# Attention scores: the low part of the queries against 64 rows of high keys, for two key chunks on the two halves of the array

**Trace summary.** One profiled execution on the slowest core, in us unless ns is written; L12 is line 12 of the kernel. 1 busy time (PEld: TensorE's weight loads), 2 busy tenths in 40 slices (PEclk: granted clock), 3 DMA queues, 4 the chain that ended last, 5 costly groups with the idle time before them and its releaser, 6 DMA issues.

```text
span 2033.3 us, 28027 instructions
## 1 busy us (share of the span) xinstructions
PE 1856.9 (91%) x8691; PEld 1462.4 (72%) x8691; DVE 1614.0 (79%) x2070; ACT 1303.5 (64%) x1921; POOL 290.0 (14%) x294
## 2 busy tenths in 40 slices
PE   6998869899899889719999999999999999999996
PEld 3776647666666666517888888888888888888884
DVE  5777547766766767487989998999899989998996
ACT  4444347666766766416777777777777777777774
POOL 0233221110111111101101100110011001110113
PEclk8999879999999999958999999999999999999998
DMA  8556480210110120039999999999999999999996
GB/s 353 172 151 170 109 228 28 63 41 22 62 44 28 52 62 10 31 120 365 396 394 390 376 377 402 389 381 370 405 386 384 368 404 386 373 384 398 380 379 245
DMA packets 108034, 512.28 MB, mean 252 GB/s; under 512 B 12064, under 2 KB 36040, under 8 KB 57296
## 3 DMA queue, kind: packets, MB, share of 16 engines
q1 hardware_dynamic: 101792, 489.11, 63.7%
q0 software_dynamic: 4752, 17.30, 3.2%
q10 hardware_dynamic: 1440, 5.24, 0.7%
HBM read 481.71 MB, written 27.28 MB: 250 GB/s over the span
## 4 chain that ended last, share of the span: by engine, by line
PE 54%; DVE 2%; DMA 1%; issue 0%; ACT 0%; POOL 0%
PE banks L1599 34%; PE banks L1624 17%; PE banks L1611 1%; PE banks L1580 1%; DVE topi L1458 1%; DVE top L1456 1%; DVE cand L1459 1%; DMA xe<-h_scratch,icol 0%; DVE raw L1554 0%; DMA out<-raw 0%; DVE ysc L1518 0%; DVE ysc L1561 0%; ACT d_hi L1421 0%; POOL out L1381 0%; DVE x_lo L1484 0%
## 5 line engine op out<-in xcount | busy, mean ns | idle before, releaser
L1490 DVE TENSOR_TENSOR w_lo<-raw,w_hi 128x2048 fp32r<-128x2048 f32 x256 | 574.8, 2287 | 67.9 <-ACT w_hi L1399 67.9
L1399 ACT ACTIVATE w_hi<-raw 128x2048 fp32r<-128x2048 f32 x256 | 470.8, 1919 | 10.5 <-DMA raw<-in_w_exp 10.4
L1599 PE MATMUL banks<-w_hi,x_hi 128*128 128x512 f32 x1024 | 406.2, 397 | 1.4 <-DVE x_lo L1484 1.4
L1599 PE MATMUL banks<-w_hi,x_lo 128*128 128x512 f32 x1024 | 400.6, 391 | 0.0
L1599 PE MATMUL banks<-w_lo,x_hi 128*128 128x512 f32 x1024 | 400.1, 391 | 0.0
L1498 DVE TENSOR_TENSOR d_lo<-raw,d_hi 128x1024 fp32r<-128x1024 f32 x256 | 296.2, 1218 | 1.5 <-ACT d_hi L1421 1.4
L1421 ACT ACTIVATE d_hi<-raw 128x1024 fp32r<-128x1024 f32 x256 | 258.1, 1060 | 38.5 <-DMA raw<-in_w_exp 24.7
L1058 DVE TENSOR_TENSOR ptl<-banks,pth 128x384 fp32r<-128x384 f32 x320 | 176.6, 555 | 66.8 <-ACT pth L995 61.5
L995 ACT ACTIVATE pth<-banks 128x384 fp32r<-128x384 f32 x320 | 156.9, 490 | 109.3 <-PE banks L1168 101.1
L1599 PEld LDWEIGHTS banks<-w_hi,x_lo 128*128 128x128 f32 x1024 | 192.9, 188 | 40.7
L1599 PEld LDWEIGHTS banks<-w_hi,x_hi 128*128 128x128 f32 x1024 | 193.2, 189 | 39.7 <-DVE x_lo L1484 1.8
(11 more groups left out here) (213 smaller groups left out, 2768.4 us busy)
## 6 DMA issues: line engine op xcount, KB each, us to landing
raw<-in_w_exp SPq DMA_DIRECT2D x384, 1024.0 KB, 8.0
a_ring<-in_w_mod SPq DMA_DIRECT2D x32, 512.0 KB, 5.0
qt<-q_scratch SPq DMA_DIRECT2D x64, 192.0 KB, 3.6
a_slot<-in_w_mod SPq DMA_DIRECT2D x8, 1024.0 KB, 12.0
a_w_raw<-in_w_in SPq DMA_DIRECT2D x3, 2048.0 KB, 30.2
q_scratch<-a_qst SPq DMA_DIRECT2D x16, 384.0 KB, 3.9
a_xt<-in_x ACTq DMA_DIRECT2D x8, 512.0 KB, 6.1
xr<-in_x SPq DMA_DIRECT2D x8, 512.0 KB, 4.0
```

Source lines behind the costliest of these rows:

```text
L1399: act.activation(w_hi[which][c][:, :], raw[which][c][:, :], ACT.Copy).then_inc(s["hi_done"], 1)
L1490: dve.tensor_tensor(w_lo[which][c][:, :], raw[which][c][:, :], w_hi[which][c][:, :].bitcast(F32), ALU.subtract).then_inc(s["lo_done"], 1)
L1599: i = pe.matmul(psum[:, 2 * (j % 2) + which, :], x_[par][:, k, :], w_, start=(k == 0 and w_ is hi and x_ is x_hi), stop=(k == KD - 1 and x ...
```

**Starting point.**

- time, median of 3 (lowest, highest): 2033.14 us (2031.74, 2034.86)
- the profiled execution's own time: 2035.89 us
- its span in the trace: 2033.3 us
- mean granted clock of TensorE: 0.964
- busy: PE, PEld, DVE, ACT, POOL: 91%, 72%, 79%, 64%, 14%
- matmuls L1152 (all forms, x288): 144.1 us, mean 500 ns
- maxima L1049 (all forms, x288): 170.8 us, mean 594 ns
- exponentials L979 (all forms, x288): 177.0 us, mean 615 ns

**Reference program.**

```python
HEAD_DIM = 64; N_Q_HEADS = 12; N_KV_HEADS = 4; SEQ = 1024; CTX_LEN = 256

def gqa_block(qi, k_all, v_all):
    s = jnp.einsum('bqkgd,bskd->bkgqs', qi, k_all).astype(jnp.float32) * (HEAD_DIM ** -0.5)
    p = jax.nn.softmax(s, axis=-1).astype(v_all.dtype)
    return jnp.einsum('bkgqs,bskd->bqkgd', p, v_all)

# in reference():
    attn_x = latent_attention(qx, kx, vx, kc, vc)     # 8 query tiles of 128 against 1024 + 256 keys
    four_x = fourier_mix(fx, w_four[l])
    x = x + g1 * (jnp.concatenate([four_x, attn_x], axis=-1) @ w_out[l])
    x = x + g2 * expert_choice_ffn(...)               # 16 experts
    return rms_norm(x, final_norm_g)
```

**Change tried.** The first and the second chunk no longer get the product of the low query part with all 128 rows of the key (high and low), but with the 64 rows of the high part alone; the product of the two low parts is left out of these two chunks and stays in the third. The first chunk's product takes partitions 0 to 63 of `qt` and `ks`, the second's partitions 64 to 127 of `qt` and of `kx`, a copy of the second chunk's high keys that a DMA of 512 KB puts on those partitions, in the SBUF of `f_tok` after its last use. Both are issued one behind the other in step 1, so that the first chunk's scores are complete one step later, and VectorE takes the maxima of the first two chunks together in step 1.

```diff
@@ build
+        f_at = nc.sbuf_base
         f_tok = sb("f_tok", [P, TL, FW], F32, K)
+        kx = nc.alloc_sbuf_tensor_at("kx", [P, NKV, UC], F32R, offset=f_at)
@@ nc_phase_a, block.sync, for n in range(TS + 2)
                 if n >= 2:
                     store(n - 2)
+                if n == TL + 1:
+
+                    sp.wait_ge(s["pm_done"], 2)
+                    sp.wait_ge(s["k_out"], 64 * TL)
+                    sp.dma_start(kx[HD:P, :, :].bitcast(F32), ks[0:HD, :, UC:2 * UC].bitcast(F32)).then_inc(s["kx_in"], 16)
                 if n < TL:
                     load(4 * n + 3)
             sp.wait_ge(s["row_out"], 16 * TL)
             sp.wait_ge(s["q_out"], 32 * TL)
             sp.wait_ge(s["k_out"], 64 * TS)
+            sp.wait_ge(s["kx_in"], 16)
@@ nc_phase_b, block.vector
                     for c in range(NCH + 1):
-                        if cur and c < NCH:
-                            lo, hi = CH[c]
-                            dve.wait_ge(s["s_done"], NS * t + NCH * i + c + 1)
-                            ins = dve.tensor_reduce(mx[:, i, c:c + 1], psum[:, (NCH * i + c) % 4, 0:hi - lo], AX, ALU.max)
+                        for j in ((), (0, 1), (2,), ())[c] if cur else ():
+                            lo, hi = CH[j]
+                            dve.wait_ge(s["s_done"], NS * t + NCH * i + j + 1)
+                            ins = dve.tensor_reduce(mx[:, i, j:j + 1], psum[:, (NCH * i + j) % 4, 0:hi - lo], AX, ALU.max)
                         if cur and c == NCH - 1:
                             chain(ins)
@@ nc_phase_b, block.tensor
                             o = psum[:, n % 4, 0:hi - lo]
                             pe.matmul(o, qt[:, i, 0, :], ks[:, i // 3, lo:hi], start=True, stop=False)
-                            pe.matmul(o, qt[:, i, 1, :], ks[:, i // 3, lo:hi], start=False, stop=True).then_inc(s["s_done"], 1)
+                            if c == 1:
+
+                                pe.matmul(psum[:, (n - 1) % 4, :], qt[0:HD, i, 1, :], ks[0:HD, i // 3, 0:UC], start=False, stop=True).then_inc(s["s_done"], 1)
+                                pe.matmul(o, qt[HD:P, i, 1, :], kx[HD:P, i // 3, :], start=False, stop=True).then_inc(s["s_done"], 1)
+                            elif c == 2:
+                                pe.matmul(o, qt[:, i, 1, :], ks[:, i // 3, lo:hi], start=False, stop=True).then_inc(s["s_done"], 1)
```

More of the change, by code:

```diff
@@ L127, in build @@
         vs = sb("vs", [P, TS, NKV, 2, HD], F32R, K)
+        f_at = nc.sbuf_base
         f_tok = sb("f_tok", [P, TL, FW], F32, K)
-        unit_in, y_t = nc_phase_a(nc, sem, a, psum, ident, ones, eps_c, ks, vs, f_tok, q_d, mod_d, x_d, ctx_d, w_mod, w_in)
+        kx = nc.alloc_sbuf_tensor_at("kx", [P, NKV, UC], F32R, offset=f_at)
+        unit_in, y_t = nc_phase_a(nc, sem, a, psum, ident, ones, eps_c, ks, vs, f_tok, kx, q_d, mod_d, x_d, ctx_d, w_mod, w_in)
         sb("y_hold", [P, 2 * N + 16], F32, K)
@@ L133, in build @@
         cand = ctx.enter_context(nc.sbuf_tensor("cand", [EH, N // 2], F32, side="right"))
-        nc_phase_b(nc, ctx, sem, sb, a, K, psum, ident, ones, rows, aff, cand, eps_c, ks, vs, y_t,
+        nc_phase_b(nc, ctx, sem, sb, a, K, psum, ident, ones, rows, aff, cand, eps_c, ks, kx, vs, y_t,
                    q_d, mod_d, h2_d, acc_d, x_d)
@@ L143, in after, with nc_phase_a @@
         eng.wait_ge(sem_, v)
-def nc_phase_a(nc, sem, a, psum, ident, ones, eps_c, ks, vs, f_tok, q_d, mod_d, x_d, ctx_d, w_mod, w_in):
+def nc_phase_a(nc, sem, a, psum, ident, ones, eps_c, ks, vs, f_tok, kx, q_d, mod_d, x_d, ctx_d, w_mod, w_in):
     KB = 1024
@@ L199, in nc_phase_a @@
         "pj0", "pj1", "pj2", "ev0", "ev1", "ev2", "sq_done", "v_done", "g_done", "ss16_done", "eps_done", "rstd16_done", "rope_done",
-        "qt_done", "qhi_done", "qlo_done", "q_out", "k_out", "mod_used", "row_mm", "row_ev", "row_out", "first_used",
+        "qt_done", "qhi_done", "qlo_done", "q_out", "k_out", "kx_in", "mod_used", "row_mm", "row_ev", "row_out", "first_used",
         "dve_order", "pool_order", "wf_zero", "chan_in", "wf_in", "pm_done", "ab_mm", "ab_done", "g_mm", "gt_done", "mid_done", "y_mm", "y_done")}
@@ L773, in nc_phase_a, with nc_phase_b @@
     return unit_in, y_t
-def nc_phase_b(nc, ctx, sem, sb, a, K, psum, ident, ones, rows, aff, cand, eps_c, ks, vs, y_t,
+def nc_phase_b(nc, ctx, sem, sb, a, K, psum, ident, ones, rows, aff, cand, eps_c, ks, kx, vs, y_t,
                q_d, mod_d, h2_d, acc_d, x_d):
```

**Forecast.** In phase B TensorE is busiest, about 63 of each 70 us, but partly set by a loop through maxima, nb and first exponential. Terms 12 + 1 - 3 - 2 = +8 us give 2040 us, range 2018 to 2056.

**Effect.** The edit cost 2.1% of the run time.

| | before | after |
|---|---|---|
| time, median of 4 (lowest, highest) | 2032.44 us (2030.83, 2034.86) | 2074.77 us (2073.1, 2076.36) |
| the profiled execution's own time | 2035.89 us | 2076.36 us |
| its span in the trace | 2033.3 us | 2074.4 us |
| mean granted clock of TensorE | 0.964 | 0.962 |
| starts of the first and the last score matmul of phase B | 266.3, 828.3 us | 265.5, 868.1 us |

The ratio is 1.0207, with a 95% interval of 1.0192 to 1.0221; that is 42 us. From the first score matmul to the last one phase B has become 602.6 us long, from 562.0 us: some 40.5 us more. Phase B starts no later (the copy of the keys is hidden), and what follows the last score matmul takes 1206.3 us, against 1205.0.

A forecast was written before the change was run, and what follows sets the result against it.

The forecast's parts named there:

- The failed step: Phase B, VectorE: first chunk's maximum, 0.685 us, now precedes nb; where VectorE was not behind, nb and exponential up to 0.6 us later.
- four to six plain slots of a tile: Phase B: each loses 0.3 to 0.4 us net, some 1.5 us a tile, 12 us in eight tiles.
- slots with a flush: Phase B: the extra value products hide the later nb and exponential there; no loss counted.
- 0.23 us off TensorE per head: Phase B: one 512-column matmul less per head if the half-array pair runs together; 96 heads make 22 us.
- a gain of 3 us for the slots 4 and 5: A tile's two projection slots, where TensorE has long work: the saved matmul surely pays, 14 slots, about 3 us.
- The copy of the keys: Phase A: the 512 KB key copy is hidden or costs 1 us; the sum books 1 us.
- A few other slots that gain: Phase B: a few slots besides the projection slots gain, 2 us in all.
- The strongest way to the other side: Phase B: TensorE sets most slots' pace, VectorE already late; some 15 of 22 us kept, 2018 us; faster got 0.32.

**Why the prediction was wrong: right direction, a fifth of the size.**

**The main cause is the place of the first chunk's maximum on VectorE.** In the kernel before, this maximum (0.69 us) stood ahead of the first `ptl` of a slot and ran while ScalarE was still making the `pth` that this `ptl` needs. In the changed kernel it stands behind that `ptl`, in one piece of 1.27 to 1.29 us with the second maximum. VectorE's idle time for `pth` went from 39.4 to 81.5 us in the 480 us from 340 to 820 us. With this swap alone made in the kernel before, and TensorE's program untouched, the kernel took 2064.2 us, 33 of the 42 us of the whole change; in the one traced execution of each kernel the attention phase grew by 27 us from it, of some 40.5 us. With the new order of TensorE and VectorE but full-row matmuls it took 2066.6 us, 35 us.

**The failed step: the rounds with a fourth item, which were taken for safe.** The times that follow are of rounds: from the third-chunk score matmul of one head slot to that of the next, as a mean over the second to seventh query tile. The prediction followed the moved maximum only to `nb` and the first exponential. It counted four to six plain slots of a tile that lose 0.3 to 0.4 us each, 1.5 us a tile, and held that the extra value products hide the delay in slots with a flush, which is the end of a group of three heads, in step 0 of the slots 0, 3, 6 and 9. The plain part was sized about right: the four rounds that start in the slots 1, 4, 7 and 10 lost 1.7 us a tile together, the plain one of slot 7 going from 3.75 to 4.29 us. The four rounds that hold the flush lost only 0.4 us. But the same slots have a fourth item, behind their third chunk, and the prediction put nothing down for it. Its transposes need the `ptl` of the second item, the one that now comes behind both maxima. In the trace of the kernel before these transposes ran at once behind the work ahead of them:

```profile
585.61 0.54 DVE L1058 TENSOR_TENSOR ptl<-banks,pth 128x384 fp32r<-128x384 f32 x1
...
586.25 0.51 PE L1168 MATMUL banks<-ident,pr 128*128 128x128 f32 x3
```

and in the changed kernel they waited:

```profile
607.41 0.54 DVE L1066 TENSOR_TENSOR ptl<-banks,pth 128x384 fp32r<-128x384 f32 x1
...
608.01 0.31 PEld L1181 LDWEIGHTS banks<-ident,pr 128*128 128x128 f32 x3 [0.71 <-DVE ptl L1066]
608.01 0.55 PE L1181 MATMUL banks<-ident,pr 128*128 128x128 f32 x3 [0.39 <-DVE ptl L1066]
```

From the third-chunk scores to them it was 1.02 us (585.23 to 586.25) and is 1.58 us (606.43 to 608.01). The four rounds of this kind went from 21.87 to 25.44 us a tile, 3.6 of the 5.6 us that a tile lost, and some 25 us in the seven tiles behind the first; the swap on VectorE alone made them 24.14 us. Both waits were tried one against the other in the changed kernel. With the second maximum moved behind this `ptl`, two of the four rounds with a fourth item gained 0.5 and 0.6 us, but the plain round went to 4.69 us since `nb` came later, 2082.5 us in all. With all maxima and `nb` ahead of it the plain round fell to 4.14 us, but the rounds with a fourth item lost 2.5 us a tile more, 2091.8 us in all. So neither `nb` nor `ptl` alone is the cause: both are on a path, in different rounds, and the first maximum now stands ahead of both.

**The pair gains nothing, also where TensorE sets the pace.** The prediction took 0.23 us off TensorE per head and booked a gain of 3 us for the slots 4 and 5 with their projection matmuls. The two half-array matmuls, the pair, do run at once (start to start 0.00 us, median of 74). The Trainium skill says the same on the page "TensorE: Matmul & The Clock Gate", in Part 3 on packing small matmuls: tiles on different row groups start within about 4 ns of each other; the trace agrees. What was left out is the way into half rows and out of them. The pair starts only 0.43 us after the full matmul ahead, where a full-row product followed after 0.34 us; the next full matmul starts 0.43 us behind the pair instead of 0.23; the three transposes there take 0.30 us instead of 0.25. In sum: 0.23 us saved; 0.10, 0.20 and 0.05 us paid. The round that is full of projection matmuls took 10.21 us before and also with VectorE's order alone changed, so that VectorE's waits play no part in it. It took 10.43 in the new order with full rows and 10.55 with the pair: the pair costs 0.12 us, as the sum says. The three rounds with projection matmuls together did not gain: 25.98 us a tile before, 26.58 with VectorE's order alone changed, 26.80 in the new order with full rows, 27.03 with the pair. Ninety-six heads make 11 us of the 0.12 us; 2074.8 against 2066.6 us with full rows in the same order is some 7 us once each is taken against its own runs of the kernel before (42.3 and 35.2 us; the intervals, 39.0 to 44.9 and 31.5 to 38.4, do not touch). The Trainium skill states the rule on the page "TensorEngine Tiling (Array Packing)", under "Key Properties": a change of tiling mode, not merely of the tile, drains TensorE. The gaps on both sides of the pair agree with it. A second sign of it: in the kernel before, with the low products on half rows in their old places and nothing beside them, which leaves out the product of the low parts in the first two chunks, the time was 2063.4 us, 32 us more.

**What held, and what did not occur.** The copy of the keys costs nothing that shows: the first score matmul of phase B starts at 265.5 us, before at 266.3. The experts' phase only moved. A few other slots that gain, 2 us in the prediction, are there as well: two rounds became 0.23 and 0.35 us shorter (8.30 to 8.07 and 6.60 to 6.25 us); they kept their length with VectorE's order alone changed, and why TensorE's new order shortens them stays open. The strongest way to the other side, VectorE already late so that the moved maximum is free, did not occur: VectorE had been waiting for `pth`, not behind.

The first tile lost less than the others, 1.9 us. One of its rounds is 14.00 us long before and 9.93 us after. In it TensorE waits for `diag` of GpSimd, 8.0 us before and 3.5 us after. GpSimd makes `diag` only behind its work on `rows`, which had itself waited 23 us for a DMA, so that `diag` starts at about the same time in both kernels (298.6 and 297.6 us), and an attention that comes later to this point waits less there.

**What to carry to other kernels.**

On an engine that runs in program order, look at what stands ahead of an operand that comes late: an instruction that is ready there can run inside the wait, and the same instruction behind it is paid for, though the busy time is the same (1614 us of VectorE in both kernels). Here 96 maxima of 0.69 us are 66 us of work, and moving them cost 33 us, half of that. Follow each result of the moved instruction's neighbours to the slot in which it is awaited, in all kinds of slots and not in the plain one alone: here the larger part of the loss, 3.6 of 5.6 us a tile, was in rounds that the prediction had passed over. And price half-array matmuls with their two borders to full-array ones: one pair between full matmuls took more time than the two full matmuls, so a longer run of half-array work between two borders would be needed before it can pay, which was not tried here.

**What the runs showed of the hardware that was not expected.**

Two 64-row matmuls of 512 columns on the two halves of the array start within 0.003 us of each other (median of 74), each recorded as 0.49 us against 0.39 us of a full-row one. Their weight loads are not taken ahead of the full-row matmul before them. In the slot shown the full-row loads of the kernel before start 0.11 us one after the other (589.04 and 589.15) and the second one 0.23 us ahead of its matmul (589.38), while the half-row loads start 0.44 us after the full-row load and together with their matmuls (610.84 and 611.28). The load of full rows behind the half rows likewise starts with its matmul at 611.70 us, 0.42 us after the pair.
